# Contiguous early tiles and a later broadcast of the pair factor, in a hybrid decoder layer on eight cores

**Trace summary.** How to read it: one execution, slowest core, us unless ns; L and a number is a source line. 1 busy time by engine, 2 the same in 40 slices (tenths; PEclk the granted TensorE clock), 3 DMA queues, 4 the chain that set the end, 5 groups by cost and what they waited for, 6 DMA issues and landing times.

```text
span 300.0 us, 4822 instructions; the slowest of 8 cores (295.3 to 300.0 us)
## 1 busy us (share of the span) xinstructions
PE 284.5 (95%) x1411; PEld 238.2 (79%) x1411; DVE 195.8 (65%) x393; ACT 142.9 (48%) x291; POOL 13.3 (4%) x25
## 2 busy tenths in 40 slices
PE   6799998999999999997999999999999999999992
PEld 5698886888888888885887887888788898789881
DVE  1495748879988688768269357638935753827543
ACT  3485489987364445537066127325603624234030
POOL 0000110000000100001001001000100000001100
PEclk9999999999999999999999999999999999999998
DMA  6899993973997233234213323311113004542303
GB/s 107 225 341 316 314 343 87 339 234 132 263 313 245 92 140 107 54 133 140 97 35 105 108 70 105 103 40 37 36 35 119 23 12 143 199 134 87 131 4 136
DMA packets 15000, 42.62 MB, mean 142 GB/s; under 512 B 1920, under 2 KB 2048, under 8 KB 14976
## 3 DMA queue, kind: packets, MB, share of 16 engines
q1 hardware_dynamic: 14832, 42.32, 44.0%
q10 hardware_dynamic: 144, 0.00, 0.0%
HBM read 41.27 MB, written 1.05 MB: 141 GB/s over the span
## 4 chain that ended last, share of the span: by engine, by line
PE 54%; DVE 13%; issue 10%; DMA 10%; ACT 10%; DVEq 1%; SPq 0%; ACTq 0%; POOLq 0%; POOL 0%
PE proj L794 27%; PE proj L898 7%; PE proj L693 4%; PE ps_state L733 4%; DMA stage<-x_own 3%; ACT w_sb L1014 3%; ACT x_sb L1088 3%; PE proj L841 3%; DMA biased<-w_pairs 2%; DMA stage<-w_blocks 2%; PE ps_pair L693 2%; PE proj L669 2%; DMA biased<-w_k_late 1%; DMA stage<-x_turned 1%; DVE w_sb L1284 1%
## 5 line engine op out<-in xcount | busy, mean ns | idle before, releaser
L794 PE MATMUL proj<-w_sb,x_sb 128*128 128x512 f32 x504 | 121.0, 395 | 0.5 <-ACT tok L1112 0.5
L794 PEld LDWEIGHTS proj<-w_sb,x_sb 128*128 128x128 f32 x504 | 92.8, 188 | 19.4 <-issue 0.6
L669 PE MATMUL proj<-w_sb,x_sb 128*128 128x512 f32 x336 | 79.2, 393 | 0.9 <-DVE w_sb L1284 0.8
L669 PEld LDWEIGHTS proj<-w_sb,x_sb 128*128 128x128 f32 x336 | 62.3, 188 | 14.5 <-issue 1.7
L1423 DVE TENSOR_TENSOR x_sb<-stage,x_sb 128x512 fp32r<-128x512 f32 x30 | 20.5, 684 | 31.4 <-ACT x_sb L1088 31.2
L1088 ACT CAST x_sb<-stage 128x512 fp32r<-128x512 f32 x30 | 18.6, 622 | 29.1 <-PE proj L794 25.8
L648 POOL TENSOR_TENSOR rs<-zs,minus_half 128x1 f32<-128x1 f32 x16 | 9.9, 626 | 201.1 <-DVE zs L1355 201.1
L1005 ACT ACTIVATE stage<-stage 128x1024 f32<-128x1024 f32 x14 | 14.9, 1066 | 1.4 <-DMA stage<-x_rows 1.4
L1107 ACT COPY tok<-proj 128x512 f32<-128x512 f32 x6 | 3.5, 586 | 24.4 <-PE proj L794 24.4
L733 PEld LDWEIGHTS ps_state<-kv_sb 128*128 128x128 f32 x112 | 13.7, 191 | 0.6
L1423 DVE TENSOR_TENSOR x_sb<-s_sb,x_sb 128x512 fp32r<-128x512 f32 x12 | 8.3, 692 | 8.8 <-ACT x_sb L1088 8.2
(11 more groups left out here) (181 smaller groups left out, 370.4 us busy)
## 6 DMA issues: line engine op xcount, KB each, us to landing
stage<-x_rows SPq DMA_DIRECT2D x17, 512.0 KB, 4.8
stage<-x_turned SPq DMA_DIRECT2D x24, 256.0 KB, 2.6
stage<-w_blocks SPq DMA_DIRECT2D x8, 512.0 KB, 6.2
kv_sb<-w_blocks SPq DMA_DIRECT2D x7, 512.0 KB, 6.9
stage<-w_out_att SPq DMA_DIRECT2D x4, 512.0 KB, 3.8
stage<-w_out_ret SPq DMA_DIRECT2D x4, 512.0 KB, 4.2
biased<-w_pairs SPq DMA_DIRECT2D x3, 512.0 KB, 6.2
stage<-x_turned SPq DMA_DIRECT2D x2, 512.0 KB, 8.9
```

What stands on the lines that cost most here:

```text
L669: mm = nc.tensor.matmul(bank[:, 0:width], rows(xp, k), w_part(b, wp, k), start=(first and k == ks[0] and xp + wp == 0), stop=(last and k = ...
L794: mm = nc.tensor.matmul(bank[:, :], left(g, xp)[:, k, :], w_sb[:, RIGHT_SLOT[p], wp, k, :], start=(p in ("P1", "P5", "P2") and k == 0 and ...
```

**Old kernel.**

| what | value |
|---|---|
| time, median of 3 runs | 302.52 us (301.39 to 304.63) |
| profiled execution, its own time | 301.78 us |
| its span, slowest core | 300.0 us (cores 295.3 to 300.0) |
| TensorE matmul busy | 284.5 us, 95% |
| TensorE weight load busy | 238.2 us, 79% |
| VectorE busy | 195.8 us, 65% |
| ScalarE busy | 142.9 us, 48% |
| DMA | 42.62 MB, 15000 packets, mean 142 GB/s |

**Task.**

```python
def reference(x, g_pre, w_in, sinks, w_out, g_post):
    h = rms_norm(x, g_pre)
    proj = einsum("bsd,dc->bsc", h, w_in)              # 1024 -> 3328 columns
    rq, rk, rv, rg, aq, ak, av, ag = split(proj)
    ret = retention(rq, rk, rv) * silu(rg)             # 4 heads of 128, chunks of 128, per-head norm
    att = swa_sink_attention(aq, ak, av, sinks) * silu(ag)   # window 128, 8 query heads, 2 kv heads
    out = einsum("bsc,cd->bsd", concat([ret, att]), w_out)
    return x + rms_norm(out, g_post)
# retention state: state = decay * state + sum_j k_j (x) v_j over all chunks before
```

**Modification.** Inputs are laid out anew on the host: `x_own` becomes two blocks of 128 x 512 and `x_own_late` of 128 x 1024, `w_akav` likewise, and `x_turned` keeps each half of a chunk as a block of its own. The bytes loaded and the order of the loads stay. `spread_rho(s + 1)` stands behind P5 of cycle s and the pair state; it stood between P4 and P3 of cycle s - 1. `scale_a(s + 1, 0)` and P1's left side of pair s + 1 are made at the head of cycle s; they were made at the end of cycle s - 1. The waits that guard the shared bank of the factor follow.

```diff
@@ load_early
-                cols = slice(0, DM) if part is None else tile_cols(piece, part)
-                sp.dma_start(early_home[piece][:, cols], source(piece)[:, cols]).then_inc(early_in[i], 16)
+                if piece[0] == "x":
+                    sp.dma_start(early_home[piece].rearrange("p (h c) -> p h c", h=2),
+                                 turned_rows(piece[1])).then_inc(early_in[i], 16)
+                    return
+                if piece[0] == "o":
+                    raw = x_own[part[0] // 2, :, :] if part[0] < HALF_KT else x_own_late
+                elif piece[1] == AKAV:
+                    raw = w_akav[part[0] // 2, :, :] if part[0] < HALF_KT else w_akav_late
+                else:
+                    raw = source(piece)
+                cols = slice(0, DM) if part is None else tile_cols(piece, part)
+                sp.dma_start(early_home[piece][:, cols], raw).then_inc(early_in[i], 16)
@@ half
-                return source(("x", chunk))[:, SEC * h:SEC * (h + 1)]
+                return x_turned[ROW_ORDER[chunk], h, :, :]
@@ spread_rho
-                if s >= 5:
-                    pe.wait_ge(att_gated, s - 4)
+                if s >= 3:
+                    pe.wait_ge(att_gated, s - 2)
@@ att_sum
-                if u + 3 < PAIRS:
-
-                    pe.wait_ge(a1_scaled, u + 4)
+
+                pe.wait_ge(a2_scaled, u + 3)
@@ TensorE, cycle s
                 product(nth_product("P5", s) - 1)
                 if s >= 1:
                     pair_state(s - 1)
                 else:
                     plain_state(1)
-                    spread_rho(1)
+                if nxt:
+                    spread_rho(s + 1)
...
                 product(nth_product("P4", s) - 1)
-                if s + 2 < PAIRS:
-                    spread_rho(s + 2)
@@ ScalarE, cycle s
-            left_high("P1", 1)
...
+                if nxt:
+                    left_high("P1", s + 1)
                 left_high("P4", s)
...
-                if s + 2 < PAIRS:
-                    left_high("P1", s + 2)
@@ scale_a
-                if half == 1 and s >= 3:
-
-                    dve.wait_ge(att_summed, s - 2)
@@ VectorE, cycle s
-            scale_a(1, 0)
             t4_low(3)
...
+                if 1 <= s <= 4:
+                    att_bias(s - 1)
                 if nxt:
+                    scale_a(s + 1, 0)
                     left_low("P1", s + 1)
                 left_low("P4", s)
-                if 1 <= s <= 4:
-                    att_bias(s - 1)
...
-                if s + 2 < PAIRS:
-                    scale_a(s + 2, 0)
@@ arguments
-    x_own = arg("x_own", P, OWN * DM)
-    x_turned = arg("x_turned", SLOTS, P, DM)
+    x_own = arg("x_own", 2, P, SEC)
+    x_own_late = arg("x_own_late", P, DM)
+    x_turned = arg("x_turned", SLOTS, 2, P, SEC)
-    w_akav = arg("w_akav", 2, P, DM)
+    w_akav = arg("w_akav", 2, P, SEC)
+    w_akav_late = arg("w_akav_late", P, DM)
```

More of the change, by code:

```diff
@@ L154, with layer @@
 OUT_AFTER = {("att", 0): "P1", ("att", 1): "P5", ("ret", 0): "P6", ("ret", 1): "P2"}
-def layer(nc, x_own, x_turned, x_rows, w_blocks, w_akav, w_pairs, w_late, w_k_late, w_out_att, w_out_ret, g_pre, sinks,
-          g_post, consts, out):
+def layer(nc, x_own, x_own_late, x_turned, x_rows, w_blocks, w_akav, w_akav_late, w_pairs, w_late, w_k_late, w_out_att,
+          w_out_ret, g_pre, sinks, g_post, consts, out):
     ctx = ExitStack()
@@ L213, in layer @@
         early_home = {("o",): flat(stage[:, 0:2, :]), ("x", 2): stage[:, 2, :],
-                      ("w", 0, 0): flat(tok[:, :, :]), ("w", 0, 1): flat(q_t[:, :, :]), ("w", 0, 2): flat(k_t[:, :, :]),
-                      ("w", 0, 3): flat(kv_sb[:, 0, :, :]), ("w", 1, 0): flat(v_own[:, :, :]),
+                      ("w", 0, 0): flat(tok[:, :, :]), ("w", 0, 1): flat(q_t[:, :, :]),
+                      ("w", 0, 2): flat(k_t[:, :, :]), ("w", 0, 3): flat(kv_sb[:, 0, :, :]), ("w", 1, 0): flat(v_own[:, :, :]),
                       ("w", 1, 1): flat(biased[:, :, :]),
@@ L502, in source, with turned_rows @@
                 kind, *at = piece
[L503 to L506, removed]
                 if kind == "n":
                     return x_rows[ROW_ORDER[at[0]], :, :]
-                if BLOCKS[at[0]] == "akav":
-                    return w_akav[at[1], :, :]
                 return w_blocks[[i for i in BLOCKS if i != "akav"].index(BLOCKS[at[0]]), at[1], :, :]
+            def turned_rows(chunk):
+                return x_turned[ROW_ORDER[chunk], :, :, :].rearrange("h p c -> p h c")
             def load_early(i):
@@ L531, in load @@
                     sp.wait_ge(first_lo, FIRST_STEPS.index(kept) + 1)
-                cols = slice(SEC if PIECES[n][0] == "h" else 0, DM)
-                sp.dma_start(piece_home(n)[:, cols], source(PIECES[n])[:, cols]).then_inc(stage_in[HOME[n]], 16)
+                home = piece_home(n)
+                if PIECES[n][0] == "x":
+                    sp.dma_start(home.rearrange("p (h c) -> p h c", h=2),
+                                 turned_rows(PIECES[n][1])).then_inc(stage_in[HOME[n]], 16)
+                elif PIECES[n][0] == "h":
+                    sp.dma_start(home[:, SEC:DM], half(PIECES[n][1], 1)).then_inc(stage_in[HOME[n]], 16)
+                else:
+                    sp.dma_start(home, source(PIECES[n])).then_inc(stage_in[HOME[n]], 16)
             def load_t(j):
@@ L935, in _ @@
             for s in range(PAIRS):
+                nxt = s + 1 < PAIRS
                 product(nth_product("P5", s) - 1)
@@ L1793, in build_program @@
     out = nc.dram_tensor("out", [OWN * P, DM], F32, kind="ExternalOutput").ap()
-    layer(nc, x_own, x_turned, x_rows, w_blocks, w_akav, w_pairs, w_late, w_k_late, w_out_att, w_out_ret, g_pre, sinks,
-          g_post, consts, out)
+    layer(nc, x_own, x_own_late, x_turned, x_rows, w_blocks, w_akav, w_akav_late, w_pairs, w_late, w_k_late, w_out_att,
+          w_out_ret, g_pre, sinks, g_post, consts, out)
     return nc
@@ L1815, in pieces @@
     def pieces(w, n):
-        k = KT // n
+        k = len(w) // P // n
         return np.ascontiguousarray(w.reshape(n, k, P, -1).transpose(0, 2, 1, 3)).reshape(n, P, -1)
@@ L1824 @@
     wk, wv = (columns(b).reshape(KT, P, SEC) for b in ("rk", "rv"))
+    akav = np.concatenate([columns("ak", P), columns("av", P)], axis=1)
     shared = {
@@ L1829 @@
         "w_blocks": np.stack([pieces(columns(b), 4) for b in BLOCKS if b != "akav"]),
-        "w_akav": pieces(np.concatenate([columns("ak", P), columns("av", P)], axis=1), 2),
+        "w_akav": pieces(akav[:DM // 2], 2),
+        "w_akav_late": pieces(akav[DM // 2:], 1)[0],
         "w_out_ret": out_pieces(w_out[:DM // 2]),
@@ L1841 @@
         rows[SLOTS - have:] = x[:have]
-        turned = rows.reshape(SLOTS, P, KT, P).transpose(0, 3, 2, 1)
-        own = turned[EARLY:].transpose(1, 0, 2, 3)
-        own = np.concatenate([own[:, :, ks].reshape(P, -1) for ks in ([0, 1], [2, 3], [4, 5, 6, 7])], axis=1)
-        in_maps.append({"x_own": np.ascontiguousarray(own), "x_rows": rows,
-                        "x_turned": np.ascontiguousarray(turned).reshape(SLOTS, P, DM),
+        turned = rows.reshape(SLOTS, P, 2, HALF_KT, P).transpose(0, 2, 4, 3, 1)
+        first = turned[EARLY:, 0].reshape(OWN, P, 2, 2, P).transpose(2, 1, 0, 3, 4)
+        late = turned[EARLY:, 1].transpose(1, 0, 2, 3)
+        in_maps.append({"x_own": np.ascontiguousarray(first).reshape(2, P, SEC),
+                        "x_own_late": np.ascontiguousarray(late).reshape(P, DM), "x_rows": rows,
+                        "x_turned": np.ascontiguousarray(turned).reshape(SLOTS, 2, P, SEC),
                         "consts": shape_constants(core), **shared})
```

**Outcome.** New time over old: 0.974, so faster.

The changed kernel takes 294.38 us (median of 4, 294.27 to 295.82), the kernel before 302.73 us beside it (median of 4): a ratio of 0.974, 95% interval 0.9699 to 0.9781, 8.3 us less.

The account below looks back on a forecast made before the run. Behind the opening TensorE was taken to bound the kernel, in the opening transfers. The sum was 302.5 - 3.6 (broadcast waits) - 0.6 (opening) = 298.3 us, between 295.3 and 301.6 us.

Parts of the forecast that it names:

- the 302.5 us of the sum: Whole kernel: the starting time from which 3.6 us and 0.6 us were taken to reach 298.3 us.
- Where the kernel is bound: Behind the opening: TensorE bounds, 60 matmuls in 13.89 us without a gap, so its queue waits go straight into the time.
- The wait at the broadcast, 3.6 us: Broadcast of a pair's factor: four TensorE waits for the diagonal, longest 2.1 us; moving it takes off all 3.6 us.
- Room for the scaling and P1's left side at the head of the cycle, 8.3 us: Head of the cycle: about 2.3 us of work plus 1.3 us for P4's left side fits, P1 coming 8.3 us later.
- The way to a slower time: Chunk B's second half freed late: next P5 waits some 1.2 us in five cycles, opening gives nothing, 304.9 us; slower 0.06.
- The opening, 0.6 us: Opening, bound by transfers: 225 GB/s against 341 GB/s later; no row shows the layout lifts that, 0.6 us taken.
- The bound: Opening, 7.5 to 15 us: at 341 GB/s its bytes would take 4.9 us, a gain of 2.6 us at most.
- TensorE's wait of 2.68 us: Opening: TensorE, starting on data at 8.77 us, was said to have waited 2.68 us for x_own's second load, 9.25 us.

**Why the prediction was wrong.**

The main cause of the measured gain is that TensorE no longer stops at the broadcast of a pair's factor. With the move of the broadcast alone the kernel took 297.38 us beside 303.73 us (0.979). With four broadcasts left out, and everything else in its old place, the ratio was 0.979 too. The second cause is the opening: the new layout alone made 0.9909.

The time came out at 294.4 us and not at 298.3 us. By the traces of the slowest cores 2.1 of these 3.9 us are the opening, put at 0.6 us and measured at 2.7 us, and 1.2 us are the stops at the broadcast, put at 3.6 us and measured at 4.8 us; the other 0.6 us is that the traced runs lie 7.5 us apart and the median after lies 8.1 us under the 302.5 us of the sum. With the stops as predicted and the opening as measured the sum would have been 296.2 us, inside the range.

1. **Where the kernel is bound.** The prediction said that behind the opening a wait of TensorE goes straight into the time. That held. When an exchange on VectorE lengthened the wait at the broadcast from 3.15 to 5.8 us (mean of eight cores), the cycles grew by 3.6 us and the kernel by 0.76%.

2. **The wait at the broadcast, 3.6 us: right mechanism, too small a size.** All four waits went, as forecast, but the cycles became 4.8 us shorter on the slowest cores, and 4.5 us on the mean of the eight, where the named waits had been 3.15 us. The missing 1.3 us (mean) were in TensorE's busy time: in the cycles it fell from 140.45 to 139.18 us. Where 0.46 us were named, the stretch from product P4 to the attention scores shrank by 0.95 us (6.53 to 5.58 us), of which the broadcast at its new place takes back 0.2 us. The rest is overlap. Twelve matmuls of P4 ahead of the stop take 3.02 us to their end, while in a stream without a stop one product follows the other after 2.78 us, so each stop costs some 0.25 us beside its wait. On one core the clock adds to it: behind a stop of 1.91 us its next product took 4.57 us and not 2.98 us, with a granted clock of 0.89 in that stretch, which is 0.2 us on the mean of the eight. The profile models the ends of matmuls, so the division between wait and overlap is the profile's; the 0.95 us goes from start to start and does not depend on it. By the Trainium skill ("Perfetto Trace Analysis", Per-engine timelines), the time in which an instruction waits for its semaphore and the spreading of that semaphore lie outside the window that the profiler reports. No run here separates these two; they are within the 0.95 us.

3. **Room for the scaling and P1's left side at the head of the cycle, 8.3 us.** That held: after the change no row shows TensorE waiting for them. The way to a slower time, a late second half of chunk B, did not come about either: no wait for P5's left side appears, and the cycles take 139.5 us.

4. **The opening, 0.6 us: the step that failed.** The prediction saw 225 GB/s at 0.90 busy against 341 GB/s later, bounded the gain at 2.6 us and took 0.6 us, since no row showed that the layout was the reason. Measured: the cycles begin 2.72 us earlier on the slowest cores (120.74 to 118.02 us), and the layout alone gave 303.73 - 301.72 = 2.0 us by the medians and 2.8 us by the ratio. With the first tiles put back as they were the whole layout gain was gone (0.9792, as with the move alone); the half chunks of `x_turned` have no part in it that shows. What counted was the wide pitch, the distance from the start of one row to the next: before, 2 KB were read of every 8 KB (`x_own`) and of every 4 KB (`w_akav`). Blocks with a pitch of 2.5 KB, and so not one run, were as good as the change (0.9753 against 0.974).

   The bound was no bound. It priced the bytes of 7.5 to 15 us alone; from 3 to 7.5 us the loads were slow already (0.75 MB on the slowest core before, 0.99 MB after), and the first full-width projection started 3.64 us earlier. The prediction also put TensorE's wait of 2.68 us down to the second load of `x_own`, the one of 9.25 us. Before, core 7:

```profile
8.00 0.62 ACT L1155 CAST x_sb<-stage 128x512 fp32r<-128x512 f32 x1 [2.18 <-DMA stage<-x_own]
11.75 0.62 ACT L1155 CAST x_sb<-stage 128x512 fp32r<-128x512 f32 x1 [2.32 <-DMA stage<-x_own]
12.52 3.27 PE L693 MATMUL ps_pair<-w_sb,x_sb 128*128 128x256 f32 x12 [0.48 <-ACT x_sb L1155]
```

   The second load landed at 11.68 us (2.43 + 9.25). The wait that ended at 8.77 us was for the first load, split at 8.00 us, and the second one cost a wait of 0.48 us. Up to the first full-width projection TensorE's idle time fell by 1.0 us (4.69 to 3.70 us) and its busy time, for the same matmuls, by 2.6 us (17.54 to 14.89 us). The first two groups of twelve took 3.27 us each before and 2.0 us each after. The cost of late tiles is thus in good part a slow TensorE behind the waits. That the clock makes it is shown on other cores (in the run with the first tiles put back, one with a granted clock of 0.52 in this stretch also took 3.27 us for twelve) and only argued for this one, whose own row gives 1.00. On the mean of the eight cores the first projection starts 2.1 us earlier, 1.4 us of it idle and 0.7 us busy time.

5. **One core for eight.** The prediction took its rows from one core, the slowest of one execution. In the metric the slowest core of every run counts, and which one it is depends on the opening and on the clock. Before, the first projection started at 18.8 to 22.2 us over the cores, afterwards at 18.2 to 19.0 us. On the mean the cycles begin 1.75 us earlier, at the slowest 2.7 us. The slowest core of the traced run of before had a mean granted clock of 0.996. In the 15 other runs of that kernel that stand beside the experiments the slowest core had 0.972 to 0.990, after the change (four runs) 0.992 to 0.997. So the usual slowest core of before probably lost time by the clock that the traced one did not show; where is not known, since those runs have no trace.

The sum with the measured terms: 2.7 + 4.8 = 7.5 us, the difference of the profiled spans (300.0 to 292.5 us). The medians of the times differ by 8.3 us, since the profiled run of before, 301.78 us, was 0.95 us under its median, and that of after, 294.28 us, only 0.1 us.

The Trainium skill ("DMA: Bandwidth & Descriptors", Latency and other measured facts) has a related case: copies whose rows lie a large power of two apart, from 512 KiB up, are slow, and a padding of 4 KiB mends it while 192 bytes do not. It gives the mechanism as an inference. The runs here show a wide pitch as slow at a far smaller distance: 8 KB and 4 KB slow, 2.5 KB not, and a dense pitch of 2 KB, itself a power of two, not either. Whether it is the power of two, the distance, or the second load that reads the other part of the same rows, whether the early or the late blocks count, and which of the two tensors matters, was not tried.

**What to carry to other kernels.**

A wait in the queue of the engine that bounds the kernel costs its row and, in this kernel, about 0.3 us for the overlap that is lost; a small operation that needs the latest result of another engine belongs where that result is surely old, here one product and a pair state later. Before advancing one producer, list all conditions of the waiting instruction: making the diagonal earlier put the other condition last and cost 0.76%. In an opening that all cores read at once, lay the rows of the first tiles close together, and read the spread of the cores: the slowest one sets the time.

**What the runs showed that was not expected.**

- While the first loads with rows of 2 KB at a pitch of 8 KB and 4 KB ran, a packet of their queue took 172 ns in the first microseconds of core 3, with dense blocks 136 ns, with a pitch of 2.5 KB 124 ns; on core 0, 351 packets at a share of 100.1% make 205 ns before, 536 at 88.5% make 119 ns after. The rows of before from 7.5 to 15 us also spread widely over the cores, from 225 to 385 GB/s, while those of after lie between 306 and 325 GB/s.
- The length of one stop does not decide alone whether the granted clock falls. With the diagonal made earlier, a core with a stop of 3.44 us had 0.79 in the 16 us around it and took 4.19 us for the nine matmuls right behind it; a core of the same run with a stop of 2.71 us, and another with 1.7 us, took 2.98 and 2.99 us for twelve, as at the full clock. Before the change a core whose longest stop was 1.91 us had 0.89 in that stretch and took 4.57 us for the next twelve, while cores with stops of 2.10 and 2.84 us kept 1.00. What decides was not tried.
